# Side work of a hybrid transformer layer placed between the chunks of its input projection

### What is the reference?

```python
def layer(x, pos, l, P, ret_S0, rg_buf0, rg_h0, ffn_buf0, attend):
    h = rmsnorm(x, P['norm1_w'][l])
    z = h @ P['w_in'][l]                                   # 1024 -> 1952
    rq, rk, rv, rgate, cq, ckv, kr, gx, gg = jnp.split(z, ...)
    o_ret, S_ret = retention_mixer(rq, rk, rv, ret_S0, pos)   # 4 heads, chunks of 128, rope on q and k
    y_ret = retention_out(o_ret, rgate, P['ret_gn_w'][l])     # norm per head, silu gate
    q_lat, q_rope, ckv, k_rope = mla_project(cq, ckv, kr, ...)  # rmsnorm of cq and ckv, rope
    o_lat = attend(l, q_lat, q_rope, ckv, k_rope)             # 8 heads, causal; decode: 16 pages of 128
    y_mla = jnp.einsum('bthr,rhd->bthd', o_lat, P['mla_w_uv'][l])
    y_rg, rg_buf, rg_h = rglru_mixer(gx, gg, ...)             # conv 4, sigmoid gates, scan over time
    x = x + jnp.concatenate([y_ret, y_mla, y_rg], axis=-1) @ P['w_out'][l]
    f, ffn_buf = conv_ffn(rmsnorm(x, P['norm2_w'][l]), ...)   # 1024 -> 2 x 2816, conv 3, silu, -> 1024
    return x + f, ...

def rglru_mixer(...):
    ...
    log_a = -RG_C * r * jax.nn.softplus(-lam)
    a = jnp.exp(log_a)
    u = jnp.sqrt(-jnp.expm1(2.0 * log_a)) * i * xc
    # h[t] = a[t] * h[t-1] + u[t];  out = h * gelu(gb)
```

### What was edited?

The tiles no longer go round in one order: units of the input projection use PSUM tiles 0 and 1, the side work between them uses 2 and 3. The latent columns come first in the order of units. Most of what stood behind the 16 units now stands between chunks of them, on every engine. The norms sum per token: six products with a column of ones give the sums with tokens on the partitions, root and reciprocal work on 128x6 (or x12, x24) elements, and six to twelve products of a broadcast column with the identity spread them over the partitions. The root of the recurrence takes tanh(q) * (1 + exp(-2q)) instead of 2 tanh(q) / (1 + tanh(q)). Page scores are copied by ACT instead of DVE, and their maximum is taken once at the end. X is stored to memory and read back in each layer, so that its place holds the decode query, scores and retention states meanwhile. The loads of pages stand between the loads of units on SP.

```diff
-ORDER = (10, 11, 12, 13, 0, 1, 2, 4, 3, 5, 6, 7, 8, 9, 14, 15)
+ORDER = (0, 1, 2, 4, 10, 11, 12, 13, 3, 5, 6, 7, 8, 9, 14, 15)
...
-DECODE_TILES = [["ds6"], ["ds7", "dn", "dm"], ["db"], ["dd", "dt0", "dt1", "dq"], ["dp0", "dp1"], ["dp2", "dp3"],
-                ["dp4", "dp5"], ["dp6"], ["dp7", "dz", "dy"]]
+DECODE_TILES = [["dn", "dm"], ["db"], ["dd", "dt0", "dt1", "dq"], ["dp0"], ["dp1"], ["dp2", "dp3"],
+                ["dp4"], ["dp5", "dp6"], ["dp7", "dz", "dy"]]
...
+EARLY_TILES = ["in0", "in1", "n1", "in2"]
+UNIT_TILES = [f"in{z}" for z in ORDER[3:]]
+SIDE_TILES = ["nckv", "ncq", "pkr", "q8", "g0r", "g0i", "pq8", "ql", "g1r", "g1i", "ds0", "ds1", "pz0", "pz1",
+              "ds2", "pz2", "pz3", "ds3", "rs0", "rs1", "ds4", "rt0", "rt1", "ds5"]
...
 @block.sync
+                for u in range(NRAW, N_IN_U + NRAW):
+                    one(l, u, 256 if u == U_KR else UW)
+                    if u in (4, 5, 6, 7):
+                        pages(l, 0, (u - 4) // 2, ((0, 1), (2, 3))[u % 2])
+                    elif 9 <= u:
+                        b = (u - 9) // 2 + 2
+                        if b < NB:
+                            if u % 2:
+                                sp.wait_ge(*filled(l, f"ds{b - 2}"))
+                            pages(l, 0, b, ((2, 3), (0, 1))[u % 2])
+                pages(l, 0, NB - 1, (2, 3))
+                for b in range(NB):
+                    sp.wait_ge(*filled(l, f"ds{b + 6}" if b < 2 else f"dp{b - 2}"))
+                    pages(l, 1, b, range(4))
...
 @block.vector
-                    link(V_.tensor_scalar(g, tau, 1.0, None, ALU.add))
-                    link(V_.reciprocal(g, g))
-                    V_.scalar_tensor_tensor(g, tau, 2.0, g, ALU.mult, ALU.mult).then_inc(S["m_ready"][0], 1)
+                    V_.scalar_tensor_tensor(g, g, 1.0, tau, ALU.add, ALU.mult).then_inc(S["m_ready"][0], 1)
...
+                lo(l, 11)
+                take(9)
+                rg_middle(0)
+                swap_rope(0)
+                lo(l, 12)
+                take(10)
+                swap_rope(1)
+                rg_scan(0)
+                rg_q(1)
+                lo(l, 13)
+                take(11)
+                rg_middle(1)
+                swap_rope(2)
+                lo(l, 14)
+                take(12)
+                swap_rope(3)
+                rg_scan(1)
...
 @block.tensor
+            def token_sums(name, col, rhs, w, ap, start=True, stop=True):
+
+                for j, t in enumerate(BLOCKS):
+                    o = col + w * j
+                    last = mm(ps(name)[:, 1, o:o + w], ap[:, t:t + P], rhs, start=start and (stop or j == 0), stop=stop and (start or j == 5))
+                return last
+
+            def spread(name, col, w):
+
+                for j, t in enumerate(BLOCKS):
+                    for i in range(w):
+                        src = RC[:, col + w * j + i:col + w * j + i + 1].broadcast_to([P, P // w])
+                        rows = slice(P // w * i, P // w * (i + 1))
+                        last = nc.tensor.matmul(ps(name)[rows, t // HB, t % HB:t % HB + P], src, const("ident"), start=True, stop=True)
+                return last
...
+                unit(9, 0, 1)
                 page_scores(0)
+                unit(9, 1, 4)
                 page_scores(1)
+                unit(9, 4, 6)
+                swap_pair(0)
+                unit(9, 6)
+                unit(10, 0, 4)
+                swap_pair(1)
+                unit(10, 4)
+                unit(11, 0, 1)
+                page_scores(2)
+                unit(11, 1, 4)
+                swap_pair(2)
+                unit(11, 4)
+                unit(12, 0, 4)
+                swap_pair(3)
+                unit(12, 4, 6)
+                page_scores(3)
+                unit(12, 6)
...
+                unit(13, 0, 5)
+                chunk_scores(0)
+                unit(13, 5)
+                unit(14, 0, 1)
+                chunk_scores(1)
+                unit(14, 1, 3)
+                page_scores(4)
+                unit(14, 3, 6)
+                turn(0)
+                unit(14, 6)
+                unit(15, 0, 1)
+                turn(1)
+                unit(15, 1, 7)
+                page_scores(5)
+                unit(15, 7)
```

More of the change, by code:

```diff
@@ L320, in one @@
-            def one(l, u, width=UW):
[L321 to L339, removed]
@@ new lines, in pages @@
+            def pages(l, phase, b, cs):
+                s, grp, q = b % 2, b // 4, b % 4
+                for c in cs:
+                    first = (4 * grp + c) * N_PAGES + 4 * q
+                    _, numbers = nc.values_load_multi_w_load_instructions(
+                        PT_SB[0:1, bass.ds(first, 4)], engines=[mybir.EngineType.SP], min_val=0, max_val=N_PHYS - 1,
+                        skip_runtime_bounds_check_because="Vector has clamped the page numbers to the pool")
+                    for a, page in enumerate(numbers):
+                        row = l * N_PHYS + page
+                        dst = KT[:, s, c, a, :] if phase == 0 else KA[32 * a:32 * a + 32, s, c, :, :].rearrange("p k n -> p (k n)")
+                        sp.dma_start(dst, (katp, kav)[phase][bass.ds(row, 1), :, :].rearrange("a p n -> p (a n)"))\
+                            .then_inc(pages_in[s], 16)
@@ L393, in _ @@
+                sp.wait_ge(*filled(l, "dy"))
+                for u in range(N_IN_U + NRAW, N_UNITS):
+                    one(l, u, UW if u < U_DN[0] or U_UP[1] <= u < U_DN[1] else (6 if u < U_UP[1] else 5) * P)
             for k in range(KD):
-                wait(sp, "xf_ready", DEPTH, k + 1)
+                sp.wait_ge(*at("xf_ready", DEPTH, k + 1))
                 sp.dma_start(y_o[k], YF[:, k, :]).then_inc(y_saved, 16)
@@ new lines, in hi_after, with hi_after_mid, down_units, square @@
+            def hi_after(l, tile, u):
+                act.wait_ge(*filled(l, tile))
+                hi(l, u)
+            def hi_after_mid(l, mid, u):
+                act.wait_ge(S["mid_used"][0], l * S["mid_used"][1] + mid + CREDIT)
+                hi(l, u)
+            def down_units(l, hf, m):
+                hi_after_mid(l, 8 * hf + m + 1, U_DN[hf] + 2 * m + 2)
+                if U_DN[hf] + 2 * m + 3 < N_UNITS:
+                    hi_after(l, f"dn{hf}_{m}", U_DN[hf] + 2 * m + 3)
+            def square(l, q, ap):
+                act.activation(SQ[:, SQ_USES[q][1], :], ap, ACT.Square).then_inc(S["sq_ready"][0], 1)
@@ L507, in chunk, with root, scale_copy, x_square @@
+            def root(l, i, w):
+                act.wait_ge(*at("n_var", l, i))
+                act.activation(RC[:, 0:w], RC[:, 0:w], ACT.Sqrt).then_inc(S["n_std"][0], 1)
+            def scale_copy(l, name):
+                act.wait_ge(*filled(l, name))
+                act.activation(two(RS[:, :]), psT(name), ACT.Copy).then_inc(emptied(name), 1)
+            def x_square(l, k, c):
                 act.activation(SQ[:, k % 2, :], X[:, k, :], ACT.Square).then_inc(S["xsq_ready"][0], 1)
-                ready()
+            def x_scaled(k, weight):
@@ new lines, in _ @@
+                after_unit(2)
+                act.wait_ge(*freed(l, "in2"))
+                act.wait_ge(*at("sq_used", l, 1))
+                square(l, 2, Z[:, 2, :])
+                act.wait_ge(*at("lam_abs", l, 1))
+                act.activation(RGP[:, 6:8], RGP[:, 4:6], ACT.Exp, scale=-1.0).then_inc(S["lam_exp"][0], 1)
+                after_unit(3)
+                root(l, 2, 12)
+                after_unit(4)
+                after_unit(5)
+                act.wait_ge(*filled(l, "q8"))
@@ L597, in _, with values @@
                 i.then_inc(emptied("ql"), 1)
-                for i in range(2):
-                    wait_full(act, l, f"rt{i}")
-                    wait(act, "kw_ready", l, 2 * i + 2)
+                for i in range(4):
+                    act.wait_ge(*at("qs_ready", l, 4))
+                    act.activation(QRB[32 * i:32 * i + 32, :, i, :], QS[64:96, :, :].rearrange("p h b -> p b h"),
+                                   ACT.Copy).then_inc(S["qrb_ready"][0], 1)
+                gates(1)
+                after_unit(8)
+                decay(0)
+                score_copy(0)
+                score_copy(1)
+                after_unit(9)
+                gelu_and_root(0)
+                after_unit(10)
+                score_copy(2)
+                decay(1)
+                after_unit(11)
+                gelu_and_root(1)
+                score_copy(3)
+                after_unit(12)
+                after_unit(13)
+                score_copy(4)
+                def values(i):
+                    act.wait_ge(*filled(l, f"rt{i}"))
+                    act.wait_ge(*at("rg_done", l, 2))
                     act.activation(VT[:, 2 * i:2 * i + 2, :], ps(f"rt{i}")[:, :, 0:256], ACT.Copy)\
                         .then_inc(emptied(f"rt{i}"), 1)
-                wait_full(act, l, "ro")
+                after_unit(14)
+                act.wait_ge(*at("kw_ready", l, 2))
+                values(0)
```

(192 more changed lines are left out.)

1158 lines of the change are left out of this document (456 added, 702 removed).

### Where does the old version spend its time?

One profiled execution on the slowest core, in us unless ns is written; L12 is line 12 of the kernel. 1 busy time (PEld: TensorE's weight loads), 2 busy tenths in 40 slices (PEclk: granted clock), 3 DMA queues, 4 the chain that ended last, 5 costly groups with the idle time before them and its releaser, 6 DMA issues. The chain is left out here.

```text
span 1590.2 us, 27767 instructions
## 1 busy us (share of the span) xinstructions
PE 1404.7 (88%) x11116; PEld 1264.9 (80%) x11116; DVE 869.6 (55%) x1443; ACT 519.0 (33%) x775; POOL 22.2 (1%) x43
## 2 busy tenths in 40 slices
PE   6987777679999999999999877775799999999996
PEld 6986443349999999999999854443599999999995
DVE  5686343343766634666556845343357665356655
ACT  4341233222433322333423312332234333233342
POOL 1001000000000000000010000000000000000000
PEclk9997778779999999999999977777899999999998
DMA  8322330332232233322353133303332232332221
GB/s 317 107 60 55 97 95 25 79 113 89 69 105 81 84 93 104 93 88 78 104 186 100 36 86 87 97 6 105 103 94 85 89 91 80 98 105 85 82 86 71
DMA packets 83249, 147.33 MB, mean 93 GB/s; under 512 B 12529, under 2 KB 45714, under 8 KB 82994
## 3 DMA queue, kind: packets, MB, share of 16 engines
q1 hardware_dynamic: 80546, 135.72, 28.9%
q0 software_dynamic: 2576, 9.84, 1.7%
HBM read 141.27 MB, written 4.45 MB: 92 GB/s over the span
## 5 line engine op out<-in xcount | busy, mean ns | idle before, releaser
L1277 PE MATMUL PS<-XNH,WH 128*128 128x260 f32 x2176 | 446.1, 286 | 36.9 <-issue 18.0
L1277 PE MATMUL PS<-XNH,WL 128*128 128x260 f32 x2176 | 442.4, 285 | 0.0
L1277 PE MATMUL PS<-XNL,WH 128*128 128x260 f32 x2176 | 442.1, 285 | 0.0
L1277 PEld LDWEIGHTS PS<-XNH,WH 128*128 128x128 f32 x2176 | 339.1, 190 | 41.0 <-issue 26.9
L464 ACT ACTIVATE WH<-RAW 128x1024 fp32r<-128x1024 f32 x200 | 211.6, 1058 | 475.7 <-PE PS L1277 423.7
L1277 PEld LDWEIGHTS PS<-XNH,WL 128*128 128x128 f32 x2176 | 338.4, 190 | 0.3
L1277 PEld LDWEIGHTS PS<-XNL,WH 128*128 128x128 f32 x2176 | 338.1, 190 | 0.4
L776 DVE TENSOR_TENSOR WL<-RAW,WH 128x1024 fp32r<-128x1024 f32 x200 | 244.8, 1224 | 167.1 <-ACT WH L464 167.0
L1277 PE MATMUL PS<-HL,WH 128*128 128x260 f32 x704 | 141.9, 283 | 0.0
L1277 PE MATMUL PS<-HH,WL 128*128 128x260 f32 x704 | 141.5, 282 | 0.0
L1277 PE MATMUL PS<-HH,WH 128*128 128x260 f32 x704 | 141.3, 282 | 0.0
(11 more groups left out here) (252 smaller groups left out, 1316.1 us busy)
## 6 DMA issues: line engine op xcount, KB each, us to landing
RAW<-in_units SPq DMA_DIRECT2D x134, 512.0 KB, 3.6
KT<-in_kat SPq DMA_DIRECT2D x256, 80.0 KB, 2.0
KA<-in_ka SPq DMA_DIRECT2D x256, 64.0 KB, 1.8
RAW<-in_units SPq DMA_DIRECT2D x32, 384.0 KB, 3.1
RAW<-in_units SPq DMA_DIRECT2D x32, 320.0 KB, 2.8
C<-in_const POOLq DMA_DIRECT2D x1, 2196.0 KB, 10.8
X<-in_x SPq DMA_DIRECT2D x8, 260.0 KB, 4.9
out_y<-YF SPq DMA_DIRECT2D x8, 260.0 KB, 2.2
```

Source lines behind the costliest of these rows:

```text
L1277: last = mm(PS[i % 4][0:rows, hb, 0:HB], w, x(kk)[:, hb * HB:(hb + 1) * HB], start=(kk == 0 and s == 0), stop=(kk == total - 1 and s == 2))
```

### How fast was the old version?

| what | us |
|---|---|
| median of 3 runs | 1585.44 (1584.86 to 1592.79) |
| the profiled execution, its own time | 1592.2 |
| its span in the profile | 1590.2 |
| PE busy, matmuls | 1404.7 (88%) |
| DVE busy | 869.6 (55%) |
| ACT busy | 519.0 (33%) |
| mean granted PE clock | 0.917 |

### What was expected?

PE's instruction stream was taken as the bound: nearly full in projections, waiting serially behind them. 54 us less for two layers, 3 for the final norm, 4 paid: 1532, shaded to 1525 us, 8 in 10 between 1492 and 1562.

### Did it help?

Faster: a run takes 1.5% less time than it did.

The changed kernel takes 1567.44 us (median of 4 runs, 1560.83 to 1572.60) against 1585.15 us for the kernel before in the same comparison: ratio 0.985, 95% interval 0.981 to 0.990. It is faster by 1.5%, 18 us. The profiled execution took 1567.34 us; its span is 1564.9 us, 25.3 us less than the span of before, because the profiled execution of before took 1592.2 us, 7 us more than the median. Differences between the two traces are therefore some 7 us larger than those between the medians.

A forecast was written before the change was run, and what follows sets the result against it.

The forecast's parts named there:

- The serial stretch: Between input projection and attention: moving small products out cuts 90.5 us to an estimated 55, 36 us less a layer.
- The growth of the projections: Input projections, per layer: 13 us more for products after filled gaps, plus 6 us of new stalls.
- Products: Input projections: moved products cost about 17 us at full clock instead of 27, new norm products 3 us.
- Gaps: Input projections: moved work fills about 7 us of the gaps that are there now, per layer.
- the 7 us that I took off the sum at the end: First projections: norms no longer hold them up, so 1532 us was shaded to 1525.
- Stalls: Input projections: 6 us of new stalls a layer, as DVE gets rotations and retention scores beside its splits.
- the way to the other side: Projection chunks: splits behind side work, unit loads behind page loads; 3 us per chunk, 96 us, near 1620; slower 0.05.
- Attention: Two page scores go and value pages are asked for earlier: 10 of 13.2 us of PE waits go, each layer.
- The final norm: End of the kernel: the shorter final norm gives 3 us.
- The first layer's 4 us for the constant tables: First layer: pays perhaps 4 us, since its norm needs the constant tables early.
- The sum: Both layers: 27 us less each, 54 together; with final norm and first layer 53 us less, 1532 us.

### Why was the prediction wrong?

**The main cause of the outcome.** The forecast was 1525 us, the measurement 1567.44 us, against 1585.15 us for the kernel before. The change gains little because the work moved between the chunks of the input projections pays almost nothing there, and most of what it does gain is in attention. Alone in the kernel before, the earlier page scores and value products of attention gave 18.6 us (1589.17 to 1570.53 us, ratio 0.989); the whole change without them gave 10.9 us (1592.21 to 1581.30 us, ratio 0.993). The largest single reason why the moved work pays so little is one wait per layer, 10.6 and 9.6 us: with only the load of one weight unit issued ahead of a wait and of the page loads behind it, and the page loads moved back by one unit, the changed kernel took 1539.64 us instead of 1561.21 us. Those 21.6 us are about half of the 42 us that lie between forecast and measurement. The rest is read from the traces and was not tested by a run: the moved products and the new norm products cost more than was forecast, and new short waits came with them.

Three stretches of a layer are compared in what follows: the projections (16 weight units), the serial stretch (from the last product of the last unit to the first query product of attention) and attention.

**The serial stretch: right in mechanism, a little too small.** Forecast was 36 us less in each layer, from 90.5 to 55 us, 40 us of PE and 15 us of waits; it fell by 42, from 90.7 to 48.9 us in the second layer. What was too high are the waits: PE's idle time there went from 24.0 us (90.40 - 66.41) to 5.4 us (48.60 - 43.18), with 43.2 us busy, and the granted clock rose from 0.75 to 0.82.

**The growth of the projections: the step that failed.** Forecast were 20 us of moved and new products, less 7 us of gaps that they fill, and 6 us of stalls, 19 us in all; measured were 41.1 us in the second layer and 45 in the first. By its terms, second layer:
- Products: forecast 17 us for the moved work and 3 us more for the norms, PE busy 29.2 us more. Added up from the timeline of PE, the moved products take some 24 us there, after some 28 us in the serial stretch. I had let all of them shrink as from the lower to the full clock, but only some had run at the lower one. The latent query had (3.58 to 1.95 us, clock 0.50 to 1.00), and so had a page score (1.97 to 1.06). The decode query product had not: it went from 2.82 to 2.74 us, because it had a granted clock of 1.00 already. Two of the rotations now stand behind a wait, and take 2.07 and 1.89 us at a clock of 0.50 and 0.58, where the other two take 1.04 us at 1.00. The norm products take 9.85 us (1.39 + 1.50 + 2.73 + 1.39 + 2.84) where they took 4.0 (1.04 + 2.97): 5.8 us more, about twice the 3 us that I gave them. Windows of before over the decode query product and over the latent query:

```profile
913.50:916.40 2.90, 2.82 (x24) 2.75 (x24) 2.73 (x5) 0.00 (x0) 2.89 (x5) 1.00 0.12 27
917.60:921.30 3.70, 3.63 (x17) 3.48 (x16) 3.49 (x8) 0.00 (x0) 0.00 (x0) 0.50 0.00 0
```

- Gaps: forecast was that 7 us of existing gaps would be filled. PE was idle for 7.9 us before and 19.8 us after. The 10.6 us wait is the greater part of that; the other 9.2 us are new short waits, for a rotation behind DVE (3.3 us), for the PSUM tile that the decode query holds (2.0 us), for the decode query itself (1.8 us) and the like. The old gaps are gone, but new ones, between the instructions of the moved work, took their place. Two of the old ones, 2.7 and 2.1 us, had stood behind the wide norms, so the 7 us that I took off the sum at the end, because the norms no longer hold up the first projections, were in part counted twice.
- Stalls: I had named both halves of the mechanism, a split behind side work and unit loads behind page loads on one queue, but as the way to the other side, spread as 3 us over 32 chunks, and had put 6 us a layer in the sum. It is not spread. It sits at the one place where SP waits for a result of PE while the next unit's load stands behind that wait: PE finishes the first page score at 859.76, SP issues the load at 865.67, ACT can round at 869.64. From the two programs side by side this could have been found before the run. The Trainium skill, "DMA: Bandwidth & Descriptors", in its section "Anatomy of one DMA", says that DMA engines do not wait on semaphores, and that a wait happens on the issuing sequencer before dispatch. The trace agrees: the load needs nothing of the page score, and is issued 5.9 us after its end, behind the wait and eight loads.

A wait costs more than its length. The 20 us window that holds it has a granted clock of 0.70, and the rotation behind it took 2.07 us, against 1.04 us with the load put first. That may be why 21.6 us came back where the two waits sum to 19.3 us in the profile beside it.

**Attention: right in size, in part by another term.** Forecast were 10 us a layer, all from an earlier request for the value pages. The stretch fell by 10.4 and 9.9 us, and with the attention part alone in the kernel before by 11.4 and 12.4 us. But in the second layer PE's idle time fell by only 5.3 us, from 45.0 (144.80 - 99.83) to 39.7 (134.90 - 95.21): its waits for value pages fell by 11.1 us, from 18.2 to 7.1, and those for ACT at the same products rose from 5.8 to 12.2 us. The other 4.6 us are busy time, and 4.1 of them (3.0 + 1.1) are the two page scores that left attention; the serial stretch holds them now, for 2.9 us. So the 10 us were in part luck. With the attention part alone, the first value pages are requested 6.7 us after the first query product of attention (988.63 against 981.92), in the kernel before 14.1 us after it (1011.96 against 997.91), and the waits for them fell from 31.3 to 14.3 us over both layers.

**The final norm: wrong, small.** Forecast were 3 us. From the last addition to X to the first scaled output it took 8.35 us before and 8.59 us after. Timeline before:

```profile
1576.04 1.11 PE L1296 MATMUL PS<-XF,C 128*128 128x260 f32 x4 [2.39 <-DVE XF L1240]
1577.19 0.70 DVE L781 TENSOR_SCALAR RS<-PS 128x520 f32<-128x520 f32 x1 [1.41 <-PE PS L1296]
...
1578.60 3.40 DVE L806 RECIPROCAL RS<-RS 128x520 f32<-128x520 f32 x1 [0.70 <-ACT RS L497]
```

and after:

```profile
1550.43 2.59 PE L1248 MATMUL PS<-C,XF 128*128 128x1 f32 x12 [2.28 <-DVE XF L770]
1553.06 0.16 DVE L755 TENSOR_SCALAR RC<-PS 128x6 f32<-128x6 f32 x1 [2.77 <-PE PS L1248]
...
1553.50 0.19 DVE L761 RECIPROCAL RC<-RC 128x6 f32<-128x6 f32 x1 [0.28 <-ACT RC L463]
1553.84 2.90 PE L1257 MATMUL PS<-C,RC 128*128 128x128 f32 x12 [0.81 <-DVE RC L761]
```

The reciprocal fell from 3.40 to 0.19 us, but PE's part grew from 1.11 to 5.49 us. Inside the projections the same norm costs 1.39 + 1.50 us of PE. For the norm ahead of the feed-forward the forecast had no term, and there the sums per token did pay: a wait of PE of 3.1 us in each layer, behind the wide reciprocal, is gone.

**The first layer's 4 us for the constant tables.** No wait of PE for them shows. Its projections did grow by 4.1 us more than those of the second layer; what that comes from is open.

**The sum.** Forecast were 27 us less a layer: -17 from the projections and the serial stretch and -10 from attention. In the second layer the trace has -0.7 and -9.9. The missing 16 us are +9.2 for the products and +12.9 for gaps and stalls, less 5.8 us that the serial stretch gave more.

### What carries over to other kernels?

Before work is moved into a dense stretch, walk the program of the engine that issues the loads beside that of the matrix engine: a load that depends on nothing must not stand behind a wait for a result that the matrix engine gives just before it needs that load. Moving such a load up by one step was worth more here (21.6 us) than either half of the change. Look up the granted clock of each product before it is moved: those that ran at 1.00 already get no shorter. Count gaps in the dense stretch as filled only when an independent instruction stands right ahead of them in the program, and add a gap wherever a moved product waits for another engine.

### What did the runs show of the hardware that was not expected?

Products with few columns are not cheap. In the projections, at a granted clock of 1.00, 24 instructions with one column took as long as 24 with eight (timeline of PE, after):

```profile
805.54 2.73 PE L1248 MATMUL PS<-C,SQ 128*128 128x1 f32 x24
...
829.13 2.74 PE L1360 MATMUL PS<-Z,UQ 128*128 128x8 f32 x24
```

That is 114 ns each, while two products of 260 columns of a weight unit follow each other every 240 ns, 120 ns each. Every one of the narrow products here brings its own 128x128 weights, and the 24 weight loads of the first row were under way for 2.77 us, 115 ns each, so they fill the same time; whether they set the 114 ns was not tried. The Trainium skill, "TensorE: Matmul & The Clock Gate", section LDWEIGHTS, gives a weight load as its columns divided by 1.2 in ns; for 128 columns that is an estimate of 107 ns, near the 114 ns of the trace.

The time that SP spends on issuing loads does not go by their size. Eight page loads of 80 KB held its queue for 5.32 us at 860.30 (0.67 us each) and 4.33 us at 866.62 (0.54 us each), one load of a unit of 512 KB for 0.43 us. The page loads take their address from a register and have page numbers read between them; which of it costs the time, no run separates. Eight page loads thus delay whatever stands behind them by nearly the 5.8 us (48 products at 120 ns) that PE spends on one weight unit.
